# Per-head sums of squares on four column groups of TensorE, squares ahead of a weight split, a spectrum taken in two halves

## The chip, the cores and the metric

One core of one Trainium2 chip. The metric is the device time in microseconds (us) of one execution of the whole program; the profile is one execution taken by the hardware profiler. The engines are called PE (TensorE; PEld is its weight load), ACT (ScalarE), DVE (VectorE), POOL (GpSimd) and SP (which issues the weight DMAs).

## What is computed

The program is a chain of two transformer blocks on 256 tokens (plus 256 context tokens) of width 1024, in float32. The change lies in one layer of it, a mixer that runs neighbourhood attention on eight heads of 64 and a long convolution side by side on the same projection:

```python
def qk_norm(t, gain):
    tf = t.astype(jnp.float32)
    return (tf * lax.rsqrt(jnp.mean(tf * tf, axis=-1, keepdims=True) + RMS_EPS) * gain).astype(t.dtype)
...
def long_conv(u, filt):
    length = u.shape[1]
    uf = jnp.fft.rfft(u.astype(jnp.float32), n=2 * length, axis=1)
    kf = jnp.fft.rfft(filt, n=2 * length, axis=0)
    return jnp.fft.irfft(uf * kf[None], n=2 * length, axis=1)[:, :length]
...
def na_hyena_mixer(h_lat, h_ctx, w_in, w_out, q_gain, k_gain, rpb, conv_w, conv_b,
                   filter_params, d_bias, ctx_out):
    p_lat = h_lat @ w_in
    p_ctx = h_ctx @ w_in
...
    k_c = qk_norm(ka_c, k_gain)
    a_lat = merge_heads(neighbourhood_attention(qk_norm(qa_l, q_gain), qk_norm(ka_l, k_gain), va_l,
                                                k_c, va_c, rpb))
    b_lat = hyena_operator(p_lat[..., 3 * NA_WIDTH:], conv_w, conv_b, filter_params, d_bias)
    o_lat = jnp.concatenate([a_lat, b_lat], axis=-1) @ w_out
```

## The kernel before

Every engine has its own hand-written program, and semaphores (`wait_ge`, `then_inc`) are all that orders them. Activations lie with features on the partitions: `qk1` is eight tiles of 128 features by 512 tokens, tiles 0 to 3 the queries, 4 to 7 the keys, two heads of 64 features in each tile. The large products run in three float16 passes (lines L638 to L640 and L655 to L657): ACT splits each weight block into a high half (`WH`, L1013), DVE computes the low half (`WL`, L1405), two blocks ahead of PE.

Around the change the order is this. `even_v` projects the values in two blocks; after its first block PE turns the product z of the convolution to tokens on partitions (`turn_z`, L858), and ACT copies it back (`copy_z`). While PE does the second block, ACT is free until that block ends, since its next job, the split of the next product's second weight block, waits for the buffer that this block reads. Behind that split ACT squares the eight tiles of `qk1` (`qk_squares`, L1246) and loads the table for square roots.

PE then adds the squares over each head: eight float32 matmuls with a stationary operand of 16 columns add into 16 partitions of one PSUM bank (L874), one partition for each head of queries and of keys. While PE goes on with the first of two spectra (`spectrum(0)`, L866, eight matmuls for the latent tokens), DVE forms mean plus epsilon (L1398) and its reciprocal (L1399), and ACT takes the square root (L1257, `head_root`) between two of the four copies of spectrum results. PE spreads the roots back over the 64 features of each head (L884, eight matmuls through three PSUM banks in turn), DVE multiplies `qk1` by spread and gain (L1715, `qk_ready`), PE does `spectrum(1)` for the context tokens, and the attention starts (scores at L752 and L755). POOL multiplies the spectra with the filter beside the attention (from L1897); its results are needed behind it.

A float32 matmul leaves two pairs of a weight load and a matmul in the trace: eight of them are "x16". Here they are called its two passes. Matmuls whose stationary operand has fewer columns or rows than 128 are issued for a part of the array: the sums of 16 columns for its first 32 columns, the scores of L752 for 64 rows.

Of the kernel before, what the change touches and what calls it, by code (L numbers as in the profile page):

```python
# [20 lines left out]
ACT = mybir.ActivationFunctionType  # L21
ALU = mybir.AluOpType
# [27 lines left out]
def shape_constants():  # L50
    f = np.float32
    eye = np.eye(P, dtype=f)
    rot = np.zeros((P, P), f)
    for i in range(64):
        rot[64 + i, i] = -1.0
        rot[i, 64 + i] = 1.0

    strip = np.zeros((P, 2 * P), f)
    strip[:, 96:128] = 1.0
    for half in range(2):  # L60
        strip[64 * half:64 * half + 64, 224 + 14 + half] = 1.0
    spread = [np.zeros((P, P), f) for _ in range(4)]
    for j in range(4):
        spread[j][32 * j] = 1.0
    mats = np.stack([eye, np.ones((P, P), f), rot, eye[::-1], np.full((P, P), D * EPS / P, f),
                     strip[:, :P], strip[:, P:], *spread], 1)


    head = np.arange(16)[:, None, None]
    head_spread = np.zeros((P, 8, P), f)  # L70
    head_spread[:16] = head == 2 * np.arange(8)[:, None] + np.arange(P) // 64

    n = 2 * SEQ
    t = np.arange(SEQ)
    ang = 2.0 * np.pi * ((t[:, None] * t[None, :]) % n) / n
    cos, sin = np.cos(ang), np.sin(ang)
    nyq = (-1.0) ** t
    cos_n, sin_n = cos.copy(), sin.copy()  # L80
    cos_n[:, 0] = nyq
    sin_n[:, 0] = nyq
    fwd = np.stack([cos, cos_n, sin, sin_n], 0).reshape(4, 2, P, SEQ).transpose(2, 0, 1, 3)
    icos, isin = 2.0 * cos.T / n, 2.0 * sin.T / n
    icos[0] = 1.0 / n
    isin[0] = nyq / n
    inv = np.stack([icos, isin], 0).reshape(2, 2, P, SEQ).transpose(2, 0, 1, 3)


    pos = np.linspace(0.0, 1.0, SEQ, dtype=f)[:, None]  # L90
    w = f(2.0 * math.pi) * np.arange(SEQ, dtype=f)[:, None] / f(SEQ)
    bands = np.linspace(1e-4, 7, 8, dtype=f)
    emb = np.concatenate([pos, np.cos(bands * w), -np.sin(bands * w)], -1).astype(f)
    deltas = np.linspace(math.log(1e-2) / 1.5, math.log(1e-2) / 0.3, HY_W, dtype=f)
    window = np.exp(-pos * np.abs(deltas)).astype(f).reshape(2, P, HY_W).transpose(1, 0, 2)

    col = np.arange(GRID_W)
    start = np.clip(col - WIN_C // 2, 0, GRID_W - WIN_C)  # L100
    seen = (col[None] >= start[:, None]) & (col[None] < start[:, None] + WIN_C)
    seen = np.tile(seen, (2, SEQ // GRID_W))[::-1].astype(f)
    na_mask = np.stack([seen, (1.0 - seen) * f(NEG)], 1)


    dist = np.arange(SEQ - 1, -1, -1)
    large = 16 + (np.log(np.maximum(dist, 1).astype(f) / f(16)) / f(math.log(2048 / 16)) * f(16)).astype(np.int32)
    bucket = np.where(dist < 16, dist, np.minimum(large, REL_BUCKETS - 1))
    onehot = np.zeros((REL_BUCKETS, BOTH), f)
    onehot[bucket, np.arange(SEQ)] = 1.0  # L110
    count = (dist <= 128).astype(f) + (dist % 4 == 0) + (dist % 16 == 0)
    rel_mask = np.zeros((N_HEADS_2, BOTH), f)
    rel_mask[:, SEQ:] = NEG

    rel_mask[:N_HEADS_A, :SEQ] = np.where(count > 0, np.log(np.maximum(count, 1)), NEG)


    inv_f = f(10000.0) ** (-np.arange(64, dtype=f) / f(64))
    ang_r = (t // GRID_W).astype(f)[:, None] * inv_f
    ang_c = (t % GRID_W).astype(f)[:, None] * inv_f  # L120
    rope = np.stack([np.stack([np.tile(fn(a).T, (2, 1)) for fn in (np.cos, np.sin)], 0) for a in (ang_r, ang_c)], 0)
    rope = rope.transpose(2, 0, 1, 3)


    j, i = np.arange(SEQ)[:, None], np.arange(SEQ)[None]
    ret = np.stack([np.abs(i - j), i >= j, j >= i, i + SEQ - j, SEQ - i + j], 0)
    ret = ret.reshape(5, 2, P, SEQ).transpose(2, 0, 1, 3)
    return {n: np.ascontiguousarray(a, dtype=f) for n, a in dict(
        k_mats=mats, k_head_spread=head_spread, k_fwd=fwd, k_inv=inv, k_emb=emb.T, k_window=window, k_na_mask=na_mask,
        k_onehot=onehot, k_rel_mask=rel_mask, k_rope=rope, k_ret=ret).items()}  # L130


def program(nc, io, out):
    ctx = ExitStack()
    with ctx:
# [3 lines left out]
        def sem(name):  # L139
            return ctx.enter_context(nc.semaphore(name))  # L140
# [28 lines left out]
        def area(off, *shape, dt=F32):  # L169
            n = int(np.prod(shape)) // (2 if dt is F16 else 1)  # L170
            a = arena[:, off:off + n]
            if dt is not F32:
                a = a.bitcast(dt)
            if len(shape) == 2:
                return a.rearrange("p (a b) -> p a b", a=shape[0])
            if len(shape) == 3:
                return a.rearrange("p (a b c) -> p a b c", a=shape[0], b=shape[1])
            return a
# [2 lines left out]
        strip = mats[:, 5:7, :].rearrange("p a b -> p (a b)")  # L181
        gather = [strip[:, 96 - 32 * j:96 - 32 * j + P] for j in range(4)]
        spread = [mats[:, 7 + j, :] for j in range(4)]
        head_sum = [strip[:, 238 - 2 * t:254 - 2 * t] for t in range(8)]

        SQ, SQ_first, SQ_mid = area(23040, DC, BOTH), area(0, DC, BOTH), area(13312, DC, BOTH)
        GH, GL = area(0, FC, BOTH, dt=F16), area(FC * SEQ, FC, BOTH, dt=F16)
# [22 lines left out]
        probs, probsT = area(23040, 3, BOTH), area(12288, 2, BOTH)  # L210
        O1 = area(25088, 4, HY_W)
        head_spread = area(12288, 8, P)
        qk_square, head_inv, head_root = area(23040, 8, BOTH), area(22016, BOTH)[0:16], area(22528, BOTH)
        hy_zt, hy_z, hy_x0 = (u1[:, n:n + 4, :] for n in (0, 4, 8))
        hy_xv, hy_tmp = area(27136, 4, BOTH), area(5120, 2, HY_W)
        hy_spec = [[area(27136 + 512 * n, HY_W) for n in range(4)],
# [58 lines left out]
        rz_ready, zh_ready, zl_ready = sem("rz_ready"), sem("zh_ready"), sem("zl_ready")  # L275
        on_sq, on_inv, on_rstd, on_ready = sem("on_sq"), sem("on_inv"), sem("on_rstd"), sem("on_ready")
        mem_loaded, mem_turned, mem_ready = sem("mem_loaded"), sem("mem_turned"), sem("mem_ready")
        roots_clear = sem("roots_clear")
        fin_turned, fin_copied, stored = sem("fin_turned"), sem("fin_copied"), sem("stored")


# [304 lines left out]
        def _(pe):  # L586
# [271 lines left out]
                        ins = turn(PS[:, 4 + t, P * c:P * c + P], hy_z[:, c, P * t:P * t + P], eye)  # L858
                    ins.then_inc(zt_turned, 1)

            def spectrum(s):
                for n in range(4):
                    if s == 1:
                        pe.wait_ge(spec_copied, n + 1)
                    for t in range(2):
                        ins = mm(PS[:, (5, 6, 7, 0)[n], :], dft[:, 2 * (n // 2) + t, P * (n % 2):P * (n % 2) + P],  # L866
                                 hy_zt[:, 2 * s + t, :], start=(t == 0), stop=(t == 1))
                    ins.then_inc(spec_mm, 1)
# [2 lines left out]
            pe.wait_ge(zt_copied, 4)  # L871
            for t in range(8):
                pe.wait_ge(qk_sq, t + 1)
                ins = mm(PS[0:16, 4, :], head_sum[t], qk_square[:, t, :], start=(t == 0), stop=(t == 7))  # L874
            ins.then_inc(qk_ms, 1)
            pe.wait_ge(dft_back, 32)
            pe.wait_ge(units_drained, drained(gi["even_v"]))
            spectrum(0)
            pe.wait_ge(qk_root, 1)
            pe.wait_ge(heads_back, 16)  # L880
            for t in range(8):
                if t >= 3:
                    pe.wait_ge(qk_ready, t - 2)
                mm(PS[:, 1 + t % 3, :], head_spread[:, t, :], head_root[:, :], start=True, stop=True).then_inc(qk_rstd, 1)  # L884
            spectrum(1)
            pe.wait_ge(qk_ready, 8)
            pe.wait_ge(nab_ready, 16)
            pe.wait_ge(spec_copied, 8)
# [122 lines left out]
        def _(act):  # L1011
# [203 lines left out]
            def run(name, **more):  # L1215
                g, after = with_next(name)
                (act_resid if g["kind"] == "resid" else act_gemm)(g, after, **more)
# [28 lines left out]
                    act.activation(qk_square[:, t, :], qk1[:, t, :], ACT.Square).then_inc(qk_sq, 1)  # L1246
                act.activation(warm[:, 1:2], mats[:, 1, 0:1], ACT.Sqrt)

            run("even_v", between={0: copy_z, 1: qk_squares})
            for s in range(2):  # L1250
                for n in range(4):
                    act.wait_ge(spec_mm, 4 * s + n + 1)
                    copy(hy_spec[s][n], PS[:, (5, 6, 7, 0)[n], :]).then_inc(spec_copied, 1)
                    if s == 0 and n == 1:
                        act.wait_ge(qk_inv, 1)
                        act.wait_ge(roots_clear, 1)
                        act.activation(head_root[0:16, :], head_inv[:, :], ACT.Sqrt).then_inc(qk_root, 1)  # L1257
                        act.activation(warm[:, 0:1], mats[:, 1, 0:1], ACT.Exp)
            act_attend(NA)
            for c in range(5):  # L1260
# [124 lines left out]
        def _(dve):  # L1385
# [10 lines left out]
            def inverse(dst, sums, n, done):  # L1396

                link(ts(dst, sums, 1.0 / n, EPS, ALU.mult, ALU.add))  # L1398
                dve.reciprocal(dst, dst).then_inc(done, 1)  # L1399
# [308 lines left out]
            run("even_qk", between={b: lambda b=b: [convolve(n) for n in range(3 * b, 3 * b + 3)] for b in range(4)})  # L1708
            run("even_v")
            dve.wait_ge(qk_ms, 1)  # L1710
            inverse(head_inv[:, :], PS[0:16, 4, :], 64, qk_inv)
            for t in range(8):
                dve.wait_ge(qk_rstd, t + 1)
                gain = col("na_q_gain" if t < 4 else "na_k_gain")
                stt(qk1[:, t, :], qk1[:, t, :], gain, PS[:, 1 + t % 3, :], ALU.mult, ALU.mult).then_inc(qk_ready, 1)  # L1715
            dve_attend(NA)
            for c in range(5):
                if c < 4:
# [110 lines left out]
        def _(pool):  # L1829
# [48 lines left out]
                pool.dma_start(dft_filter[m], io["k_fwd"][:, m]).then_inc(filt_loaded, 16)  # L1878
            pool.dma_start(dft[:, 2:4, :], io["k_fwd"][:, 3]).then_inc(dft_back, 16)
            pool.wait_ge(filt_k, 5)  # L1880
            pool.memset(head_root[:, :], 0.0).then_inc(roots_clear, 1)
            pool.dma_start(idft, io["k_inv"].rearrange("p m t f -> p (m t) f")).then_inc(dft_back, 16)
            pool.wait_ge(gl_done, FC)
            pool.dma_start(head_spread, io["k_head_spread"]).then_inc(heads_back, 16)
# [70 lines left out]
```

## Time and profile before

| | us |
|---|---|
| time, median of three runs | 2648.72 |
| lowest and highest of them | 2646.86, 2650.33 |
| the profiled execution, its own time | 2647.48 |
| its span from first to last instruction | 2645.4 |
| PE busy in that span | 2547.4 (96%) |

The profiled execution lies 1.24 us under the median; 2.08 us of its time lie outside the span. Times in the views below are microseconds from the start of the span, and the stage of the change lies between 559 and 604.

### The profile page before, as it was taken

To read this page: it belongs to the slowest core of one execution; us is meant where nothing else is said; L and a number is where in the kernel's file an instruction comes from. 1 tells how busy PE (TensorE), PEld (TensorE's weight loads), DVE (VectorE), ACT (ScalarE), POOL (GpSimd) and SP (SyncE) were. 2 spreads that over 40 slices of the span, in tenths; PEclk is the share of its full clock that TensorE was granted. 3 is DMA by queue.
4 is the path that set the end of the run, shared out by engine and by line. 5 is a ranking of instruction groups with operands and counts; after the bars stand their busy time and mean duration, and the time that the engine had idled before them with its cause. 6 is when DMAs were issued, how large, how long until landed. Compare 5 with 4: busy or idle time off the path is not lost.

```text
span 2645.4 us, 45206 instructions
## 1 busy us (share of the span) xinstructions
PE 2547.4 (96%) x17871; PEld 1673.6 (63%) x17871; DVE 1354.6 (51%) x1911; ACT 1089.7 (41%) x1610; POOL 246.0 (9%) x236
## 2 busy tenths in 40 slices
PE   7999999999999999999999999999999999989999
PEld 4444444456544444444444568878888888777887
DVE  6556434463465553365432534366656654555664
ACT  6444323244354442354333311344545544444553
POOL 1133000004000000000003100120010010010001
PEclk8999999999999999999999999999999999999999
DMA  9896632320156653356552333148775755333574
GB/s 297 190 214 192 185 97 63 99 80 1 51 157 190 190 170 99 108 180 190 159 153 84 104 101 94 53 137 233 204 203 172 215 161 153 101 108 109 173 213 127
DMA packets 657965, 384.20 MB, mean 145 GB/s; under 512 B 10907, under 2 KB 654336, under 8 KB 657720
## 3 DMA queue, kind: packets, MB, share of 16 engines
q1 hardware_dynamic: 653432, 369.27, 47.9%
q0 software_dynamic: 3840, 11.44, 2.8%
q8 instruction: 86, 1.41, 0.2%
q10 hardware_dynamic: 576, 1.83, 0.2%
q14 instruction: 31, 0.25, 0.0%
HBM read 381.41 MB, written 1.08 MB: 145 GB/s over the span
## 4 chain that ended last, share of the span: by engine, by line
PE 89%; DVE 7%; ACT 2%; issue 1%; SPq 1%; POOL 0%; DMA 0%; ACTq 0%; DVEq 0%; POOLq 0%
PE PS L638 24%; PE PS L639 23%; PE PS L640 23%; PE PS L752 2%; PE PS L657 1%; PE PS L655 1%; PE PS L656 1%; DVE arena L1579 1%; DVE WL L1405 1%; PE PS L778 1%; PE PS L933 1%; PE PS L615 1%; DVE XL L1585 1%; ACT WH L1013 1%; PE PS L598 1%; PE PS L599 1%
## 5 line engine op out<-in xcount | busy, mean ns | idle before, releaser
L638 PE MATMUL PS<-XH,WH 128*128 128x256 f16 (+1 forms) x2912 | 947.9, 326 | 29.8 <-DVE XL L1585 15.9
L639 PE MATMUL PS<-XL,WH 128*128 128x256 f16 (+1 forms) x2912 | 947.3, 325 | 0.0
L640 PE MATMUL PS<-XH,WL 128*128 128x256 f16 (+1 forms) x2912 | 946.7, 325 | 0.0
L1405 DVE SCALAR_TENSOR_TENSOR WL<-W,WH 128x1024 f16<-128x1024 f32 (+1 forms) x520 | 665.1, 1317 | 285.0 <-ACT WH L1013 284.9
L1013 ACT ACTIVATE WH<-W 128x1024 f16<-128x1024 f32 (+1 forms) x520 | 551.0, 1106 | 602.4 <-PE PS L640 500.9
L638 PEld LDWEIGHTS PS<-XH,WH 128*128 128x128 f16 x2912 | 287.6, 99 | 216.7 <-issue 27.8
L640 PEld LDWEIGHTS PS<-XH,WL 128*128 128x128 f16 x2912 | 288.2, 99 | 181.6 <-issue 4.1
L639 PEld LDWEIGHTS PS<-XL,WH 128*128 128x128 f16 x2912 | 287.9, 99 | 171.1 <-issue 3.3
L638 PE MATMUL PS<-arena,WH 128*128 128x256 f16 (+1 forms) x1184 | 379.4, 320 | 1.2 <-DVE WL L1405 1.2
L639 PE MATMUL PS<-arena,WH 128*128 128x256 f16 (+1 forms) x1184 | 379.3, 320 | 0.0
L640 PE MATMUL PS<-arena,WL 128*128 128x256 f16 (+1 forms) x1184 | 379.2, 320 | 0.0
L1061 ACT ACTIVATE arena<-PS 128x512 f32<-128x512 f32 (+1 forms) x132 | 64.5, 488 | 512.9 <-PE PS L640 512.9
L1469 DVE SCALAR_TENSOR_TENSOR arena<-PS,arena 128x512 f32<-128x512 f32 (+1 forms) x132 | 73.6, 558 | 368.3 <-ACT arena L1061 368.3
L1013 ACT ACTIVATE arena<-arena 128x1024 f16<-128x1024 f32 (+4 forms) x292 | 208.1, 753 | 77.3 <-DMA arena<-in_w_mod 51.2
L1839 POOL TENSOR_TENSOR arena<-arena 128x256 f32<-128x256 f32 (+1 forms) x60 | 80.2, 1337 | 1334.1 <-ACT arena L1105 1330.2
L1423 DVE SCALAR_TENSOR_TENSOR arena<-arena 128x1024 f16<-128x1024 f32 x124 | 149.9, 1251 | 41.8 <-ACT arena L1013 41.8
L638 PEld LDWEIGHTS PS<-arena,WH 128*128 128x128 f16 x1184 | 116.0, 98 | 72.8 <-issue 3.6
L640 PEld LDWEIGHTS PS<-arena,WL 128*128 128x128 f16 x1184 | 116.0, 98 | 69.8
L639 PEld LDWEIGHTS PS<-arena,WH 128*128 128x128 f16 x1184 | 116.0, 98 | 69.6 <-issue 0.6
L1484 DVE TENSOR_SCALAR arena<-PS 128x1024 f32<-128x1024 f32 (+2 forms) x44 | 43.2, 982 | 176.6 <-PE PS L640 110.1
L1538 DVE SCALAR_TENSOR_TENSOR X<-PS,modT,X 128x256 f32<-128x256 f32 x80 | 34.1, 479 | 151.9 <-PE PS L640 151.9
L1013 ACT ACTIVATE arena<-PS 128x256 f32<-128x256 f32 (+1 forms) x117 | 49.4, 435 | 148.6 <-PE PS L768 86.0
(242 smaller groups left out, 2357.9 us busy)
## 6 DMA issues: line engine op xcount, KB each, us to landing
arena<-in_w_mod SPq DMA_DIRECT2D x72, 1024.0 KB, 8.4
W<-in_ffn_a_in SPq DMA_DIRECT2D x88, 512.0 KB, 5.1
W<-in_ffn_b_in SPq DMA_DIRECT2D x88, 512.0 KB, 4.7
W<-in_w_ffn_gu SPq DMA_DIRECT2D x88, 512.0 KB, 4.2
W<-in_ret_in SPq DMA_DIRECT2D x48, 512.0 KB, 4.2
W<-in_ffn_a_out SPq DMA_DIRECT2D x32, 704.0 KB, 5.6
W<-in_ffn_b_out SPq DMA_DIRECT2D x32, 704.0 KB, 5.8
W<-in_w_ffn_down SPq DMA_DIRECT2D x32, 704.0 KB, 5.7
```

What stands on the lines that cost most here:

```text
L638: mm(dst, wh, xh, start=(kp == 0 and c == 0), stop=False, skip_group_check=True)
L639: mm(dst, wh, xl, start=False, stop=False, skip_group_check=True)
L640: return mm(dst, wl, xh, start=False, stop=(kp == g["parts"] - 1 and c == kc - 1), skip_group_check=True)
L752: ins = mm(s, q, k, start=(c == 0), stop=(c == len(U["q"]) - 1 and U["bias"] is None), skip_group_check=True)
L1013: return act.activation(dst, src, ACT.Copy, scale=scale)
L1061: act.activation(ffn_s[:, k, 0:T], PS[:, 2 * k, 0:T], ACT.Silu, scale=1.0 / W_SCALE).then_inc(silu_done, 1)
L1405: stt(WL[:, k, t, 0:g["kc"], :], W32[:, k, t, 0:g["kc"], :], W_SCALE, WH[:, k, t, 0:g["kc"], :], ALU.mult, ALU.subtract).then_inc(lo_ready, 1)
L1423: stt(MWL[k][:, t], M32[k][:, :, P * t:P * t + P], W_SCALE, MWH[k][:, t], ALU.mult, ALU.subtract).then_inc(mod_lo, 1)
L1469: stt(ffn_g[:, k, 0:T], PS[:, 2 * k + 1, 0:T], 1.0 / W_SCALE, ffn_s[:, k, 0:T], ALU.mult, ALU.mult)\
L1484: ts(dst, src, g["scale"] / W_SCALE, None, ALU.mult).then_inc(units_drained, 1)
L1538: ins = stt(X[:, c, tok], PS[:, 2 * (u % 2) + t, tok], gate, X[:, c, tok], ALU.mult, ALU.add)
L1839: tt(N["sq"][:, 0, 0:N["T"]], N["sq"][:, 0, 0:N["T"]], N["sq"][:, c, 0:N["T"]], ALU.add).then_inc(added_up, 1)
```

## The change

The sums of one head pair are now 32 columns wide, and matmul t writes the 32 partitions from 32·(t mod 4): four tiles go to four groups of 32 columns of the array, and the second four (the keys) add to the same groups at two other columns. The mean, reciprocal and square root then run over 128 partitions instead of 16 (124 rows of them hold no sum or nothing that is used, and the spread has zeros there), so the clearing of `head_root` by POOL and its semaphore fall away, and `head_root` moves to where the first squares were. ACT does the squares right behind `copy_z`, ahead of the split of the second weight block. The spread uses four banks and stands in two halves, each followed by half of `spectrum(1)`.

```diff
-    head_spread[:16] = head == 2 * np.arange(8)[:, None] + np.arange(P) // 64
+    for tile in range(8):
+        for half in range(2):
+            head_spread[32 * (tile % 4) + 14 + 2 * (tile // 4) + half, tile, 64 * half:64 * half + 64] = 1.0
...
-        head_sum = [strip[:, 238 - 2 * t:254 - 2 * t] for t in range(8)]
+        head_sum = [strip[:, 224 - 2 * (t // 4):256 - 2 * (t // 4)] for t in range(8)]
...
-        qk_square, head_inv, head_root = area(23040, 8, BOTH), area(22016, BOTH)[0:16], area(22528, BOTH)
+        qk_square, head_inv, head_root = area(23040, 8, BOTH), area(22016, BOTH), area(23040, BOTH)
...
-            def spectrum(s):
-                for n in range(4):
+            def spectrum(s, parts=range(4)):
+                for n in parts:
...
-                ins = mm(PS[0:16, 4, :], head_sum[t], qk_square[:, t, :], start=(t == 0), stop=(t == 7))
+                ins = mm(PS[32 * (t % 4):32 * (t % 4) + 32, 4, :], head_sum[t], qk_square[:, t, :], start=(t < 4), stop=(t >= 4),
+                         skip_group_check=True)
...
-            for t in range(8):
-                if t >= 3:
-                    pe.wait_ge(qk_ready, t - 2)
-                mm(PS[:, 1 + t % 3, :], head_spread[:, t, :], head_root[:, :], start=True, stop=True).then_inc(qk_rstd, 1)
-            spectrum(1)
+            for half in range(2):
+                for t in range(4 * half, 4 * half + 4):
+                    if t >= 4:
+                        pe.wait_ge(qk_ready, t - 3)
+                    mm(PS[:, 1 + t % 4, :], head_spread[:, t, :], head_root[:, :], start=True, stop=True).then_inc(qk_rstd, 1)
+                spectrum(1, range(2 * half, 2 * half + 2))
...
-            run("even_v", between={0: copy_z, 1: qk_squares})
+            run("even_v", between={0: lambda: (copy_z(), qk_squares()), 1: lambda: None})
...
-                        act.wait_ge(roots_clear, 1)
-                        act.activation(head_root[0:16, :], head_inv[:, :], ACT.Sqrt).then_inc(qk_root, 1)
+                        act.activation(head_root[:, :], head_inv[:, :], ACT.Sqrt).then_inc(qk_root, 1)
...
-            inverse(head_inv[:, :], PS[0:16, 4, :], 64, qk_inv)
+            inverse(head_inv[:, :], PS[:, 4, :], 64, qk_inv)
...
-                stt(qk1[:, t, :], qk1[:, t, :], gain, PS[:, 1 + t % 3, :], ALU.mult, ALU.mult).then_inc(qk_ready, 1)
+                stt(qk1[:, t, :], qk1[:, t, :], gain, PS[:, 1 + t % 4, :], ALU.mult, ALU.mult).then_inc(qk_ready, 1)
...
-            pool.memset(head_root[:, :], 0.0).then_inc(roots_clear, 1)
```

On ACT, at the end of `even_v`, before: the four copies of z (from PSUM), the second weight split, the squares, the table and its first use, then two spectrum copies and the square root.

```order
L1013 ACTIVATE WH<-W 128x1024 x2
L1013 ACTIVATE arena<-PS 128x512 x4
L1013 ACTIVATE WH<-W 128x1024 x2
L1246 ACTIVATE arena<-arena 128x512 x8
L1247 ACT_TABLE_LOAD
L1247 ACTIVATE warm<-mats 128x1
L1013 ACTIVATE arena<-PS 128x512 x2
L1257 ACTIVATE arena<-arena 16x512
```

The same place in the changed kernel, where the lines of ACT stand one or two further down.

```order
L1015 ACTIVATE WH<-W 128x1024 x2
L1015 ACTIVATE arena<-PS 128x512 x4
L1248 ACTIVATE arena<-arena 128x512 x8
L1249 ACT_TABLE_LOAD
L1249 ACTIVATE warm<-mats 128x1
L1015 ACTIVATE WH<-W 128x1024 x2
L1015 ACTIVATE arena<-PS 128x512 x2
L1258 ACTIVATE arena<-arena 128x512
```

The squares, the table load and its first use stand ahead of the second weight split (`WH`), and the square root covers 128 partitions.

On PE, from the last matmul of `even_v` to the first scores, before, with what each waits for.

```order
L657 MATMUL PS<-WH,XL 128x256
L874 MATMUL PS<-arena,mats 16x512 [waits qk_sq,zt_copied]
L874 MATMUL PS<-arena,mats 16x512 [waits qk_sq] x7
L866 MATMUL PS<-arena 128x512 [waits units_drained,dft_back]
L866 MATMUL PS<-arena 128x512 x7
L884 MATMUL PS<-arena 128x512 [waits heads_back,qk_root]
L884 MATMUL PS<-arena 128x512 x2
L884 MATMUL PS<-arena 128x512 [waits qk_ready] x5
L866 MATMUL PS<-arena 128x512 [waits spec_copied]
...
L752 MATMUL PS<-arena 128x512 [waits spec_copied,nab_ready,qk_ready]
```

The same place in the changed kernel.

```order
L657 MATMUL PS<-WH,XL 128x256
L874 MATMUL PS<-arena,mats 32x512 [waits qk_sq,zt_copied]
L874 MATMUL PS<-arena,mats 32x512 [waits qk_sq] x7
L866 MATMUL PS<-arena 128x512 [waits units_drained,dft_back]
L866 MATMUL PS<-arena 128x512 x7
L886 MATMUL PS<-arena 128x512 [waits heads_back,qk_root]
L886 MATMUL PS<-arena 128x512 x3
L866 MATMUL PS<-arena 128x512 [waits spec_copied]
...
L886 MATMUL PS<-arena 128x512 [waits qk_ready] x4
L866 MATMUL PS<-arena 128x512 [waits spec_copied]
...
L752 MATMUL PS<-arena 128x512 [waits spec_copied,nab_ready,qk_ready]
```

The count of matmuls is the same; the second four spreads now stand between the two halves of the second spectrum.

## Rows read from the trace of the kernel before

**Rows 1.** The page: the span, and each engine's busy time in it.

```profile
span 2645.4 us, 45206 instructions
PE 2547.4 (96%) x17871; PEld 1673.6 (63%) x17871; DVE 1354.6 (51%) x1911; ACT 1089.7 (41%) x1610; POOL 246.0 (9%) x236
```

**Rows 2.** Chain of waits, 556 to 612: start, us, engine and line.

```profile
574.73 7.03 PE PS L874 x16
...
588.82 6.87 PE PS L884 x16
595.68 6.88 PE PS L866 x16
602.59 0.60 ACT arena L1013
```

**Rows 3.** Timeline of PE: start, us, form, count, idle before and its releaser.

```profile
571.75 0.27 PE L657 MATMUL PS<-WH,XL 128*128 128x256 f16 x1
574.73 7.03 PE L874 MATMUL PS<-arena,mats 128*16 128x512 f32 x16 [2.70 <-ACT arena L1246]
581.68 7.13 PE L866 MATMUL PS<-arena 128*128 128x512 f32 x16
...
603.33 1.09 PE L752 MATMUL PS<-arena 64*128 64x512 f32 x2 [0.78 <-ACT arena L1013]
604.35 0.70 PE L755 MATMUL PS<-arena,mats 128*128 128x256 f32 x2
604.98 1.12 PE L752 MATMUL PS<-arena 64*128 64x512 f32 x2
```

**Rows 4.** Timeline of PE's weight loads for the sums, third and last of sixteen.

```profile
575.16 0.09 PEld L874 LDWEIGHTS PS<-arena,mats 128*16 128x16 f32 x1 [0.34 <-ACT arena L1246]
...
580.73 0.10 PEld L874 LDWEIGHTS PS<-arena,mats 128*16 128x16 f32 x1 [0.33 <-issue]
```

**Rows 5.** Timeline of ACT, from the first weight split to the square root.

```profile
559.83 2.00 ACT L1013 ACTIVATE WH<-W 128x1024 f16<-128x1024 f32 x2 [6.36 <-PE PS L657]
561.74 2.04 ACT L1013 ACTIVATE arena<-PS 128x512 f32<-128x512 f32 x4
572.06 2.00 ACT L1013 ACTIVATE WH<-W 128x1024 f16<-128x1024 f32 x2 [8.28 <-PE PS L657]
573.97 4.25 ACT L1246 ACTIVATE arena<-arena 128x512 f32<-128x512 f32 x8
578.24 1.28 ACT L1247 ACT_TABLE_LOAD   x1
...
585.91 0.61 ACT L1257 ACTIVATE arena<-arena 16x512 f32<-16x512 f32 x1
```

**Rows 6.** Timeline of DVE over the same stretch.

```profile
573.20 2.35 DVE L1405 SCALAR_TENSOR_TENSOR WL<-W,WH 128x1024 f16<-128x1024 f32 x2
581.79 0.68 DVE L1398 TENSOR_SCALAR arena<-PS 16x512 f32<-16x512 f32 x1 [6.24 <-PE PS L874]
582.50 3.34 DVE L1399 RECIPROCAL arena<-arena 16x512 f32<-16x512 f32 x1
```

**Rows 7.** Line L1399 alone: ns (least, median, most), first and last start, forms.

```profile
L1399 DVE RECIPROCAL inv<-inv x4: 1753/1753/1754, 1686.0 to 1756.5; 128x256 f32<-128x256 f32 x4
```

**Rows 8.** Windows: busy of PE, PEld, DVE, ACT, POOL; granted clock, DMA share, GB/s.

```profile
574.70:581.70 7.00, 6.97 (x17) 1.49 (x17) 0.85 (x1) 5.00 (x9) 0.00 (x0) 1.00 0.53 152
640.00:656.00 16.00, 16.00 (x102) 12.09 (x100) 6.74 (x23) 7.91 (x23) 0.00 (x0) 1.00 0.00 1
693.00:694.00 1.00, 1.00 (x4) 0.36 (x3) 0.00 (x0) 0.00 (x0) 0.00 (x0) 0.50 0.00 0
```

**Rows 9.** Timeline of PE around 692, where the granted clock changes.

```profile
692.71 0.59 PE L638 MATMUL PS<-XH,WH 128*128 128x512 f16 x1 [2.98 <-issue]
...
696.05 0.38 PE L640 MATMUL PS<-XH,WL 128*128 128x512 f16 x1
696.26 0.38 PE L638 MATMUL PS<-XH,WH 128*128 128x512 f16 x1
```

More of the change, by code:

```diff
@@ L66, in shape_constants @@
                      strip[:, :P], strip[:, P:], *spread], 1)
-    head = np.arange(16)[:, None, None]
     head_spread = np.zeros((P, 8, P), f)
-    head_spread[:16] = head == 2 * np.arange(8)[:, None] + np.arange(P) // 64
+    for tile in range(8):
+        for half in range(2):
+            head_spread[32 * (tile % 4) + 14 + 2 * (tile // 4) + half, tile, 64 * half:64 * half + 64] = 1.0
     n = 2 * SEQ
@@ L277, in program @@
         mem_loaded, mem_turned, mem_ready = sem("mem_loaded"), sem("mem_turned"), sem("mem_ready")
-        roots_clear = sem("roots_clear")
         fin_turned, fin_copied, stored = sem("fin_turned"), sem("fin_copied"), sem("stored")
```

## Prediction

> **What bounds the kernel now.** I read the page first: PE is busy 96% of the span [rows 1], so a change pays what it takes off PE's own sequence, and what another engine gains pays nothing by itself. Next the chain of waits over the stage [rows 2, 3]: from 574.73 on it runs on PE without a break through sums, first spectrum, spread and second spectrum, about 7 us each, and then 0.60 us through an ACT copy into the attention. The timeline of PE shows two gaps [rows 3]: 2.70 us ahead of the sums, released by the squares (L1246), and 0.78 us ahead of the first scores, released by the last spectrum copy (L1013). The timelines of ACT and DVE say why the first gap is there and what is queued behind it [rows 5, 6]. So two things in this stage can be shortened: the first gap, and the sums.
>
> **The squares ahead of the split.** The last matmul of `even_v` starts at 571.75 [rows 3]. ACT then splits a weight block (572.06, 2.00 us) and only then squares, from 573.97 [rows 5]; PE waits for the first square. Before that split ACT stands idle for 8.28 us [rows 5]. Moved ahead of it, squares, table load and first use follow the copies of z, which end at 561.74 + 2.04 = 563.78; squares 4.25 and table 1.28 end them at 569.31 [rows 5], and the table's first use is a single column. That leaves over 2 us to 572.06, so the split starts when it did and the moved work costs nothing. If that cover were gone, the split would start late, and behind it DVE's low half and then the inverse, which is queued behind that half on DVE. The gap of 2.70 us goes.
>
> **The sums.** Third to last weight load are 13 steps in 580.73 - 575.16 = 5.57 us [rows 4], so a pass takes a slot of 0.4285 us. Sixteen make 6.86 us; from 574.73 to the spectrum at 581.68 [rows 3] it is 6.95, so the step back to a full-width matmul costs 0.09. No row shows two matmuls on different column groups, so the cost is bounded. From above: no overlap, 16 slots, 6.86. From below: four matmuls at once, twice two slots, 1.71. Between them I take the order of the program: in every row passes start in it. The second pass of a matmul uses the same 32 columns as its first and cannot start before that has streamed; the next matmul stands behind it and uses other columns, so its first pass can start beside it. Each matmul then adds one slot: 8 + 1 slots, 3.86 us, nearer to the lower row than to the upper. If a weight load (0.10 us [rows 4]) is not taken ahead and shows at each of the seven steps, it is 4.56.
>
> **The step into column groups.** It was hidden in the gap, and now stands on the path. The nearest rows are the attention's [rows 3]: from L755 (full width) to L752 (64 rows) 604.98 - 604.35 = 0.63 us, of which two slots of 256 columns are 0.43; the step costs 0.20. The other way it is 604.35 - 603.33 - 0.86 = 0.16. I take 0.20. The Trainium skill (TensorEngine Tiling (Array Packing), section Tiling Modes, key properties) says that changing the tiling mode drains the engine; that speaks against this change, and the trace agrees with the 0.16 and 0.20 us above; without the drain the gain would be 0.20 us more.
>
> **The sum.** Before, from the start of the last matmul of `even_v` to that of the spectrum, 581.68 - 571.75 = 9.93 us. After: that matmul's own slot 0.11 (half the 0.21 us between two float16 starts of 512 columns [rows 9]), 0.20, 3.86 and 0.09, together 4.26. Gain 9.93 - 4.26 = 5.67 us; 4.97 with the weight loads showing.
>
> **Mean, reciprocal and root over 128 partitions.** Cost nothing: a reciprocal of 256 columns takes 1.75 us over 128 partitions [rows 7], one of 512 takes 3.34 over 16 [rows 6], so columns set it. What is late next is this chain. The last pass of the sums would start at 571.75 + 0.31 + 8 x 0.4285 = 575.49 and its result follow 0.6 us after (sixteen passes take 7.03 [rows 3], 15 slots of it between starts), at 576.1; DVE's weight half ends at 573.20 + 2.35 = 575.55, just earlier. Mean and reciprocal take 581.79 to 585.84 [rows 6], 4.05 us, to 580.2; the root 0.61 [rows 5], to 580.9. PE wants it behind the first spectrum, at 576.01 + 16 slots = 582.87. The cover is 2.0 us, as before: 586.52 [rows 5] against 581.68 + 6.86 = 588.54.
>
> **The spread in halves, POOL.** The spread before lasts 6.87 us for sixteen slots [rows 2], so its three banks never held it up, and a fourth bank gains nothing. The same 32 passes stand in another order; the first half of the second spectrum is copied earlier, but the scores still wait for its last copy, so the 0.78 us stay. Dropping POOL's clearing gains nothing: it stands long before this stage. POOL's multiplications start with the last matmul of the second spectrum as before, move with PE, and are done before 640, while PE goes on with the attention past 656 [rows 8].
>
> Behind the stage PE stays the bound, and all waits there are relative to it, so I expect the gain to reach the end. Against the profiled execution's own 2647.48 us it gives 2641.81; the median of the runs is 1.24 us above that execution, and by it the time is 2643.05. I forecast 2643.0. A measurement of this kernel can tell about 0.2%, 5.3 us, from no change, so the forecast lies just beyond that line.
>
> One thing is not in the sum. After PE's 2.98 us wait at 692.71 the granted clock is 0.50, the lower of its two levels (1.2 of 2.4 GHz) [rows 8, 9]; the eight matmuls from 692.71 to 696.05 take 3.34 us instead of 8 x 0.21 = 1.7, a loss of 1.6. After the 2.70 us wait removed here the clock stayed at 1.00 in this execution. Where another execution loses there, the gain is up to 1.6 us more; a shifted wait elsewhere can take as much back. I leave it at nothing and keep 1.6 us either way in mind for the range.
>
> **Rivals.**
> - *All four groups at once.* The second pass of a matmul does not hold up the next matmul, and the sums take 1.71 us: gain 9.93 - 0.40 - 1.71 = 7.82, time 2640.9. Then the spectrum would start at 573.86, the values are stored by 573.20, the root is ready at 575.55 + 4.05 + 0.68 = 580.3 and PE wants it at 580.7: still hidden, barely. For it: nothing in the data ties the groups together. Against: passes start in order in every row. Chance 0.20. The Trainium skill (TensorE: Matmul & The Clock Gate, Part 3, Packing small matmuls) has matmuls on different column groups starting about 4 ns apart, three of them 2.38 times as fast as in turn, and says that starts keep program order; no run here shows it yet; 6.86 / 2.38 is 2.9 us, a gain of 6.6, as an estimate from that page.
> - *No overlap.* The groups only divide the work and each pass still takes a slot: gain 9.93 - 0.40 - 6.86 = 2.67, the gap alone, time 2646.05. For it: no row shows any two float32 passes overlapping. Chance 0.16.
> - *The change does not do what it says*: the sums cost a drain at each change of group (0.16 to 0.20 us, eight times or more), or the root comes late, and under 2 us are left, 2646.7 or more. Chance 0.07.
> - *The clock falls*, slower than before. If work on a quarter of the array let the granted clock go to 1.2 GHz through sums, spectra and spread, the 20.9 us from 581.68 to 602.59 [rows 2, 3] and the 3.86 us of sums would double: 24.8 more, 5.67 less, 2667.8. A stretch at half clock costs what it takes at full, so it decides from 5.67 us of work on, and beyond 0.2% from 11 us. Against it: sums on 16 columns kept 1.00 for 7 us [rows 8]. Chance 0.05.
>
> **Numbers.** Forecast with its two sizes 0.52, all at once 0.20, no overlap 0.16, little left 0.07, slower 0.05. The forecast's own range is 2642 to 2644.5. Over all cases: from 2640.2 (all at once, with some clock regained) to 2646.8 (no overlap, with some lost), which leaves out the last two cases. Of the forecast's 0.52, 0.31 lies beyond 5.3 us; with all-at-once faster is 0.51; the rest of it, no overlap and little left make 0.44; slower 0.05.
>
> **What would show it.** The gap ahead of L874 gone and its first pass some 0.3 us behind the last start of `even_v`: the squares. Passes of L874 starting in pairs, one slot between pairs, the last about 3.4 us behind the first: the overlap in program order; four starts together would be the first rival, sixteen even steps the second. The first spectrum starting near 576.0. No gap ahead of L886, and 0.78 us still ahead of the first scores. Wrong it would be if weight loads hold up each pass, or if a gap of a microsecond or more appears ahead of the spread.

## The result, and the profile after

The changed kernel took 2638.02 us (median of five runs, 2636.21 to 2646.25), the kernel before in the same comparison 2648.72 (2646.7 to 2651.0). The ratio is 0.9965 with a 95% interval of 0.9954 to 0.9977: 9.3 us less, between 6.1 and 12.2. A ratio here is estimated from the fast executions alone and is not the quotient of two medians, which lie 10.70 us apart. The forecast of 2643.0 and its range, 2640.2 to 2646.8, are missed; the change gained more.

The profiled execution is the slowest of the five, 2646.25 us, so its span must be read by stages. The page of the changed kernel, the lines that answer to [rows 1]:

```profile
span 2644.2 us, 45204 instructions
PE 2542.3 (96%) x17871; PEld 1670.3 (63%) x17871; DVE 1354.2 (51%) x1911; ACT 1089.7 (41%) x1610; POOL 245.5 (9%) x235
```

The timeline of PE over the changed stage, from the last matmul of `even_v` to the first scores; it answers to [rows 2, 3].

```profile
579.15 0.27 PE L657 MATMUL PS<-WH,XL 128*128 128x256 f16 x1
579.35 1.92 PE L874 MATMUL PS<-arena,mats 128*32 128x512 f32 x16
581.21 7.13 PE L866 MATMUL PS<-arena 128*128 128x512 f32 x16
588.18 3.60 PE L886 MATMUL PS<-arena 128*128 128x512 f32 x8
591.61 3.60 PE L866 MATMUL PS<-arena 128*128 128x512 f32 x8
595.04 3.60 PE L886 MATMUL PS<-arena 128*128 128x512 f32 x8
598.48 3.60 PE L866 MATMUL PS<-arena 128*128 128x512 f32 x8
602.85 1.09 PE L752 MATMUL PS<-arena 64*128 64x512 f32 x2 [0.78 <-ACT arena L1015]
```

The wait of 2.70 us is gone, and the sixteen passes of the sums take 1.92 us in all. From the last start of `even_v` to the first scores it is 602.85 - 579.15 = 23.70 us; before it was 603.33 - 571.75 = 31.58 [rows 3]. Below, this distance is called the stage; it is 7.88 us shorter.

But `even_v` ended 7.40 us later than before, ahead of anything that the change touches. The waits of PE between 150 and 200 in this execution name the place; the kernel before, as first profiled, has no wait of PE there:

```profile
PE PS L598 <- DVE arena L1424: 4.3, 2, 3.3
PE PS L638 <- DVE WL L1406: 1.1, 1, 1.1
```

The numbers are the sum of the waits in us, how many they are, and the longest. Their chain leads back to a modulation weight that took 16.47 us to land (the page of the kernel before has a median of 8.4 us for these loads):

```profile
165.03 16.47 DMA arena<-in_w_mod
```

The two waits make 5.4 us. The clock adds to them: from 183 to 193 it was 0.50, with PE busy for 6.81 us, where the kernel before had 1.00; half clock costs half of that work, 3.4 us as an estimate. That is 8.8 us at this place; until 150 this execution had been 1.5 us ahead (the same matmul starts at 148.75 here and at 150.21 before).

### The profile page after: what moved, and what is told of

The parts are those of the page before. It is cut to its first block, busy times and chain, and to the rows that moved or that the text cites. A ratio compares the mean times of both kernels' runs of the same rounds, so it can differ in the third digit from the quotient of the medians.

```text
span 2644.2 us, 45204 instructions
## 1 busy us (share of the span) xinstructions
PE 2542.3 (96%) x17871; PEld 1670.3 (63%) x17871; DVE 1354.2 (51%) x1911; ACT 1089.7 (41%) x1610; POOL 245.5 (9%) x235
## 4 chain that ended last, share of the span: by engine, by line
PE 86%; DVE 7%; DMA 2%; ACT 2%; issue 1%; SPq 1%; POOL 0%; ACTq 0%; DVEq 0%; POOLq 0%
PE PS L638 23%; PE PS L639 23%; PE PS L640 23%; DMA arena<-in_w_mod 2%; PE PS L752 2%; DVE WL L1406 2%; PE PS L657 1%; PE PS L655 1%; PE PS L656 1%; PE PS L778 1%; DVE arena L1580 1%; PE PS L935 1%; PE PS L615 1%; ACT WH L1015 1%; PE PS L755 1%
```

## The experiments

The first two columns of the table are the comparison by time (ratio to the kernel before, 95% interval), the third is the profile's stage. Where the first two are blank, the kernel was executed once. Each run has its edit, its expectation as written before it ran, and what it showed below.

| kernel | ratio | interval | stage, us |
|---|---|---|---|
| r1_after_again | 0.9954 | 0.9937 to 0.9971 | 23.70 |
| r2_squares_only | 0.9982 | 0.9966 to 0.9998 | 28.82 |
| r3_groups_only | 0.9992 | 0.9969 to 1.0014 | 29.15 |
| r4_no_halves | 0.9967 | 0.9944 to 0.9991 | 23.71 |
| r5_same_group_next | | | 23.72 |
| r6_groups_0101 | | | 23.71 |
| r7_norm_groups | 0.9937 | 0.9914 to 0.9960 | 23.70 |
| r8_before_again | | | 33.16 |
| r9_gap_filled | 0.9999 | 0.9983 to 1.0015 | 31.50 |
| r10_before_third | | | 33.27 |
| r11_before_fourth | | | 31.58 |

**r1_after_again**: the changed kernel, no edit.

> The changed kernel once more. From the last matmul of even_v to the first scores the profiled execution took 23.70 us instead of 31.58, a gain of 7.88, but it also lost 7.4 us ahead of that stage, where PE waited for a modulation weight near 185. Theory 1, that loss is a late transfer of one execution and no part of the change: the stage is again 23.7, the loss is gone, ratio near 0.9970 (7.9 us less). Theory 2, the change gains more than its stage, through the clock: stage 23.7 and a ratio of 0.9965 or less. Theory 3, the change itself delays that transfer: the loss near 185 is there again.

Median 2639.52 against 2649.77, by the ratio 12.2 us less (7.7 to 16.7), and the stage is 23.70 again. The ratio fits theory 2 better than theory 1 but does not decide between them: this interval and the first both hold the 7.88 us of the stage, and r4_no_halves below, with the same stage, has 0.9967. The late weight came again in this profile (PE waited 4.1 us at L598 there), as theory 3 has it; but r8 below, the kernel before, has it too.

**r2_squares_only**, on the kernel before:

```diff
-            run("even_v", between={0: copy_z, 1: qk_squares})
+            run("even_v", between={0: lambda: (copy_z(), qk_squares()), 1: lambda: None})
```

> The kernel before with the squares moved ahead of the weight split and nothing else. Theory 1, only the gap of 2.70 us goes: stage 31.58 - 2.67 = 28.9 us, sixteen even slots of sums, ratio 0.9990. Theory 2, the gap also cost clock in some executions: the same stage, and 3 to 4.3 us less in time, ratio 0.9984 to 0.9988.

The stage is 28.82, 2.76 us less, as both theories have it; in time it is 4.8 us less (0.5 to 9.0), which cannot tell the two apart. PE's timeline shows the sums 0.20 us behind the last start and the spectrum sixteen slots on:

```profile
583.52 0.27 PE L657 MATMUL PS<-WH,XL 128*128 128x256 f16 x1
583.72 7.04 PE L874 MATMUL PS<-arena,mats 128*16 128x512 f32 x16
590.69 7.13 PE L866 MATMUL PS<-arena 128*128 128x512 f32 x16
```

**r3_groups_only**, on the changed kernel:

```diff
-            run("even_v", between={0: lambda: (copy_z(), qk_squares()), 1: lambda: None})
+            run("even_v", between={0: copy_z, 1: qk_squares})
```

> The changed kernel with the squares back behind the weight split. Theory 1, sums on four groups are faster than ACT makes squares: the gap ahead of the first sum stays at 2.7 us, the sums then go at the pace of the squares (0.53 us each), the last ends one matmul (0.86 us) behind the last square, spectrum 7.6 us behind the last start of even_v instead of 9.93; stage 29.3 us, gain 2.3. With r2 that is 5.0 of the 7.9 us, so that the two edits are worth more together than apart. Theory 2, they add up: a gain of 5.2, stage 26.4.

Theory 1 holds: stage 29.15, 2.43 us less. In time the interval (0.9969 to 1.0014) includes 1, so the profile decides. The gap is there, and behind it the sums go at ACT's pace: the weight loads of one matmul (a pair) follow those of the one before after 0.52 us, each released by a square. PE, then PEld:

```profile
570.89 0.27 PE L657 MATMUL PS<-WH,XL 128*128 128x256 f16 x1
573.87 4.59 PE L874 MATMUL PS<-arena,mats 128*32 128x512 f32 x16 [2.71 <-ACT arena L1248]
```

```profile
574.30 0.14 PEld L874 LDWEIGHTS PS<-arena,mats 128*32 128x32 f32 x2 [0.32 <-ACT arena L1248]
574.82 0.14 PEld L874 LDWEIGHTS PS<-arena,mats 128*32 128x32 f32 x2 [0.38 <-ACT arena L1248]
```

Apart the two edits shorten the stage by 2.76 and 2.43 us, together by 7.88: the squares must be done before fast sums pay in full.

**r4_no_halves**, on the changed kernel:

```diff
-            for half in range(2):
-                for t in range(4 * half, 4 * half + 4):
-                    if t >= 4:
-                        pe.wait_ge(qk_ready, t - 3)
-                    mm(PS[:, 1 + t % 4, :], head_spread[:, t, :], head_root[:, :], start=True, stop=True).then_inc(qk_rstd, 1)
-                spectrum(1, range(2 * half, 2 * half + 2))
+            for t in range(8):
+                if t >= 4:
+                    pe.wait_ge(qk_ready, t - 3)
+                mm(PS[:, 1 + t % 4, :], head_spread[:, t, :], head_root[:, :], start=True, stop=True).then_inc(qk_rstd, 1)
+            spectrum(1)
```

> The changed kernel with all eight spreads ahead of the whole second spectrum (four banks kept). Theory 1, the halves gain nothing, since the three banks never held up the spread and the scores wait for the same last copy: stage 23.7 us, within 0.2 of the changed kernel. Theory 2, with the spectrum earlier the spread would wait for DVE's multiplications and the halves hide that: stage longer by 0.5 us or more, with gaps ahead of the spread.

Stage 23.71: the halves gain nothing, and no gap stands ahead of the spread (L885 here) without them:

```profile
583.83 7.13 PE L866 MATMUL PS<-arena 128*128 128x512 f32 x16
590.80 7.03 PE L885 MATMUL PS<-arena 128*128 128x512 f32 x16
```

**r5_same_group_next** and **r6_groups_0101**, on the changed kernel: the order of the eight sums, nothing else.

```diff
-            for t in range(8):
+            for t in (0, 4, 1, 5, 2, 6, 3, 7):
```

```diff
-            for t in range(8):
+            for t in (0, 1, 4, 5, 2, 3, 6, 7):
```

> The changed kernel with the eight sums in the order 0, 4, 1, 5, 2, 6, 3, 7, so that two matmuls on the same column group stand next to each other. Theory 1, matmuls on different groups pass only when nothing ahead is blocked: a matmul whose group is busy holds up all behind it, so tile 4 waits two slots for tile 0 and tile 1 starts with it: 10 slots of 0.43 us, 4.3 us from first sum to spectrum's start (plus the step of 0.14). Theory 2, each group has its own queue and later matmuls overtake a blocked one: 4 slots as in the changed kernel, 1.86 us. Theory 3, what was forecast, a slot for each matmul and program order of passes: 9 to 16 slots here too, but then the changed kernel would not show 4.

> The same with the order 0, 1, 4, 5, 2, 3, 6, 7, groups 0 1 0 1 2 3 2 3. Theory 1 (a blocked matmul holds up all behind it): tiles 4 and 5 start at slot 2, tiles 2 and 3 beside them, 6 and 7 at slot 4: 6 slots, 2.6 us and the step. Theory 2 (own queues): 4 slots, 1.86 us.

Theory 2 in both: the order makes no difference. The windows of r5_same_group_next, one slot of 0.43 us each, for L874 alone (PE with its number of passes in flight, PEld, clock, DMA share, GB/s); then line L874 of both runs, r5 first (ns: least, median, most; first and last start):

```profile
571.63:572.06 0.43, 0.34 (x4) 0.18 (x8) 1.00 0.00 0
572.06:572.49 0.43, 0.43 (x8) 0.15 (x4) 1.00 0.00 0
572.49:572.92 0.43, 0.43 (x8) 0.15 (x4) 1.00 0.00 0
572.92:573.35 0.43, 0.43 (x8) 0.00 (x0) 1.00 0.00 0
```

```profile
L874 PE MATMUL PS<-arena,mats x16: 592/592/617, 571.7 to 573.1; 128*32 128x512 f32 x16
```

```profile
L874 PE MATMUL PS<-arena,mats x16: 592/592/617, 575.3 to 576.7; 128*32 128x512 f32 x16
```

Four passes start in the first slot, four more in each of the next three (a pass is seen for 0.59 us, so a window also counts the four of the slot before). The rows do not name the tiles, but the count decides: the sixteen passes are four for each group, and passes on the same columns start one slot apart [rows 4], so four slots suffice only if all four groups start in the first. Tile 4, which stands second in the program, must wait two slots for tile 0's columns, and tiles 1 to 3 overtake it.

**r7_norm_groups**, the changed kernel with the norms' sums (L615, the weights `strip[:, 96:128]` are 32 columns of ones) on column groups too:

```diff
-                        ins = mm(PS[:, BANK_N, 0:q], gather[j], N["sq"][:, c, q * j:q * j + q], start=False,
-                                 stop=(c == DC - 1 and j == 3), skip_group_check=True)
+                        ins = mm(PS[32 * j:32 * j + 32, BANK_N, 0:q], strip[:, 96:128], N["sq"][:, c, q * j:q * j + q], start=False,
+                                 stop=(c == DC - 1), skip_group_check=True)
```

> The changed kernel, and in all twelve norms too the sums of squares on four column groups: the four matmuls of a chunk, each of 128 columns of weights with 32 of them filled, become matmuls of 32 columns on groups 0 to 3. In the last norm of the changed kernel the square of the last chunk ends at 2632.10 and the reciprocal starts near 2633.2, 1.1 us later. Theory 1, the four start at once and the weight loads (0.19 us each, 16 in a norm's end) shrink: 0.5 to 0.8 us less in each of ten to twelve norms, 5 to 9 us in all, ratio to the kernel before 0.9935 to 0.995. Theory 2, the step into and out of column groups (0.20 and 0.14 us) takes most of it back: at most 2 us, ratio as of the changed kernel.

This fits theory 1: 16.7 us less than the kernel before (10.6 to 22.8), median 2634.14, the fastest version here by its ratio. Its interval overlaps that of the changed kernel, and the two were not compared with each other, so the time alone does not exclude theory 2. The last norm shows the mechanism. In the changed kernel, the last square on ACT, and the reciprocal on DVE:

```profile
2631.68 0.42 ACT L1107 ACTIVATE arena<-X 128x256 f32<-128x256 f32 x1 [3.19 <-DVE X L1539]
```

```profile
2633.29 0.56 DVE L1563 RECIPROCAL inv<-PS 128x64 f32<-128x64 f32 x1 [1.65 <-PE PS L615]
```

and in r7_norm_groups the square, the four sums of that chunk, and the reciprocal:

```profile
2613.27 0.42 ACT L1107 ACTIVATE arena<-X 128x256 f32<-128x256 f32 x1 [3.18 <-DVE X L1539]
```

```profile
2613.74 0.32 PE L615 MATMUL PS<-arena,mats 128*32 128x64 f32 x8 [0.54 <-ACT arena L1107]
```

```profile
2614.13 0.56 DVE L1563 RECIPROCAL inv<-PS 128x64 f32<-128x64 f32 x1 [0.89 <-PE PS L615]
```

From the square's end to the reciprocal it was 2633.29 - 2632.10 = 1.19 us and is 2614.13 - 2613.69 = 0.44, 0.75 us less, where theory 1 has 0.5 to 0.8. How much of it comes from shorter weight loads and how much from four groups at once, this run does not separate.

**r8_before_again, r10_before_third, r11_before_fourth**: the kernel before, no edit.

> The kernel before once more, for a second profile of it. Theory 1, the gain lies in the stage alone: 31.58 us from the last matmul of even_v to the first scores, clock 1.00 behind the gap, and from there to the end within what the other profiles show (2037.8 to 2042.1 us). Theory 2, the gap costs clock in most executions: granted clock near 0.50 behind it and a stage 1 to 2 us longer.

> The kernel before once more, a third profile. Theory 1, the half clock behind the gap in the second was an exception: stage 31.6 us. Theory 2, it comes in a good part of executions: stage 31.6 or up to 33.2 us, with the granted clock at 0.50 in the longer one.

> The kernel before, a fourth profile, with the same two expectations: stage 31.6 us at clock 1.00, or up to 33.2 us with the clock at 0.50 behind the gap.

Two of the four profiles of the kernel before have the longer stage, 33.16 and 33.27 us, at half clock behind the gap; the first and the fourth have 31.58 with the clock at 1.00. PE and the granted clock in r10_before_third (columns of the second as in [rows 8]):

```profile
576.21 8.72 PE L874 MATMUL PS<-arena,mats 128*16 128x512 f32 x16 [2.70 <-ACT arena L1246]
584.87 5.42 PE L866 MATMUL PS<-arena 128*128 128x512 f32 x12
```

```profile
577.20:578.20 1.00, 1.00 (x2) 0.15 (x1) 0.00 (x0) 1.00 (x3) 0.00 (x0) 0.50 0.69 168
578.20:579.20 1.00, 1.00 (x3) 0.18 (x2) 0.00 (x0) 1.00 (x3) 0.00 (x0) 0.50 1.03 303
```

The wait is the same 2.70 us as in the first profile, but the sums take 8.72 us instead of 7.03 [rows 3]. And r8_before_again has the late weight (waits of PE between 150 and 200), so it is not the change that brings it:

```profile
PE PS L598 <- DVE arena L1423: 4.9, 2, 3.9
```

**r9_gap_filled**, on the kernel before:

```diff
             pe.wait_ge(zt_copied, 4)
+            for _ in range(6):
+                mm(PS[:, 5, 0:SEQ], ones, mats[:, 0:2, :].rearrange("p a b -> p (a b)"), start=True, stop=True, skip_group_check=True)
```

> The kernel before with six extra matmuls (float32, 256 columns, into a bank that is free there, their result is not used) in the gap ahead of the sums, 6 x 0.43 = 2.6 us of work in place of the wait of 2.70. Theory 1, only the wait itself costs: stage 31.6 us and the time of the kernel before in every execution. Theory 2, the gap costs clock in some executions of the kernel before (stage 33.16 us in its second profile): with the gap filled the granted clock stays at 1.00 and the stage at 31.6 us; in time 0 to 1.6 us less, too little for the interval of this comparison, so the profile decides.

The gap holds work (L873 here), and the clock of gap and sums is 1.00:

```profile
581.78:584.55 2.77, 2.75 (x14) 2.09 (x12) 2.57 (x3) 2.57 (x4) 0.00 (x0) 1.00 0.00 0
584.55:591.52 6.97, 6.97 (x16) 1.47 (x16) 0.92 (x1) 5.07 (x9) 0.00 (x0) 1.00 0.55 150
```

The stage is 613.17 - 581.67 = 31.50. The time, 0.9999 (0.9983 to 1.0015), says nothing, as was expected; and since half of the profiles of the kernel before keep the clock without any filling, one profile that keeps it agrees with theory 2 and proves nothing.

## Why the prediction was wrong

**The step that failed** is the size of the sums: "Each matmul then adds one slot: 8 + 1 slots, 3.86 us". They took four slots, 579.35 to 581.21, or 1.86 us with the step back to full width. The step before it in the argument, that the next matmul stands behind the second pass of the one ahead and so starts no earlier, was taken from matmuls that all used the same columns. Weight loads of the changed kernel (its PEld timeline) show eight loads within 0.16 us and then four a slot:

```profile
579.35 0.16 PEld L874 LDWEIGHTS PS<-arena,mats 128*32 128x32 f32 x8 [0.21 <-issue]
579.81 0.13 PEld L874 LDWEIGHTS PS<-arena,mats 128*32 128x32 f32 x4 [0.30 <-issue]
580.24 0.13 PEld L874 LDWEIGHTS PS<-arena,mats 128*32 128x32 f32 x4 [0.30 <-issue]
```

Both passes of all four groups are loaded at once; a pass waits for its own columns only, and r5 and r6 show that it does so whatever stands between. What came is the first rival: it gave 7.82 us for the stage, the profiles show 7.88. Of what the Trainium skill (TensorE: Matmul & The Clock Gate, Part 3, Packing small matmuls) states, the near-simultaneous starts agree with the changed kernel's trace, where four passes are in flight in a window that opens 0.01 us behind the first start and lasts 0.04 us; that starts keep program order does not hold for these float32 passes in r5_same_group_next, and the measurement decides. Its 2.38 times for three groups stands beside 4 times for four groups here, 16 passes in 4 slots.

```profile
579.36:579.40 0.04, 0.04 (x4) 0.04 (x8) 1.00 0.00 0
```

**The clock**, put at nothing with 1.6 us either way, is the second term that was mis-sized. The gap cost 1.58 and 1.69 us of clock in two of four profiles of the kernel before, 0.8 us on the mean of the four. Without the gap it did not come: the stage is 23.70 to 23.72 us in all six profiles that have both edits (after, r1, r4 to r7). The range had room for this: its lower end, 2640.2, lies 0.7 us below four groups at once (2640.9), though the prediction named 1.6. It had none for what follows; 2638.02 lies 2.2 us below it.

**From the scores to the end.** The four profiles of the kernel before agree there: 2041.86 to 2042.19 us. The changed kernel and its reordered versions (after, r1, r4, r5, r6) have 2041.35, 2040.27, 2037.82, 2039.46 and 2037.58, on average 2.7 us less, though no instruction there is changed. One place of it can be seen: the 2.98 us wait ahead of `even_out`. It was followed by half clock in all four profiles of the kernel before (the first in [rows 9]), and still in two of these five, after and r5. After first, then r1_after_again, where it was not:

```profile
692.23 0.58 PE L638 MATMUL PS<-XH,WH 128*128 128x512 f16 x1 [2.98 <-issue]
692.61 0.63 PE L639 MATMUL PS<-XL,WH 128*128 128x512 f16 x1
```

```profile
693.71 0.38 PE L638 MATMUL PS<-XH,WH 128*128 128x512 f16 x1 [2.98 <-issue]
693.93 0.38 PE L639 MATMUL PS<-XL,WH 128*128 128x512 f16 x1
```

In r1 the matmuls follow at 0.22 us from the start, in the first profile at about 0.42 (eight in 3.34 us [rows 9]). Stage 7.88, clock behind the gap 0.8 and this 2.7 make 11.4 us as an estimate from single executions; it lies inside the intervals of the changed kernel (6.1 to 12.2 and 7.7 to 16.7). Whether the shorter stage changes how often such waits end at half clock, or whether these five executions were lucky, is not settled, and the cause of the 2.7 us stays open: r2 and r9, which have the old sums, show 2039.16 and 2040.23 there, r3 2041.46, and r9 kept full clock behind the same 2.98 us wait.

**What held.** The squares' move cost nothing: ACT ended the table's first use 2.6 us before the split, which started when PE freed the buffer. The changed kernel's ACT (answers to [rows 5]):

```profile
571.05 4.28 ACT L1248 ACTIVATE arena<-arena 128x512 f32<-128x512 f32 x8
575.34 1.28 ACT L1249 ACT_TABLE_LOAD   x1
576.64 0.20 ACT L1249 ACTIVATE warm<-mats 128x1 f32<-128x1 f32 x1
579.46 2.00 ACT L1015 ACTIVATE WH<-W 128x1024 f16<-128x1024 f32 x2 [2.62 <-PE PS L657]
...
586.97 0.63 ACT L1258 ACTIVATE arena<-arena 128x512 f32<-128x512 f32 x1 [1.43 <-DVE arena L1400]
```

The step into column groups: the first sum starts 0.20 us behind the last start of `even_v`, of which 0.11 are that matmul's slot, so 0.09 instead of the 0.20 taken from the attention's rows. Mean, reciprocal and root over 128 partitions take as long as over 16: 0.68, 3.35 and 0.63 us against 0.68, 3.34 and 0.61. (Of the 128, sixteen hold sums that are used, four in each group; the other 112, not 124 as the description of the change has it, meet zeros in the spread.) What was to be late next is late next: the mean waits behind DVE's weight half, and the root ends at 587.60, while the first spectrum ends at 581.21 + 6.86 = 588.07, so 0.47 us of cover are left where the rival had 0.4. DVE (answers to [rows 6]):

```profile
580.60 2.35 DVE L1406 SCALAR_TENSOR_TENSOR WL<-W,WH 128x1024 f16<-128x1024 f32 x2
582.87 0.68 DVE L1399 TENSOR_SCALAR arena<-PS 128x512 f32<-128x512 f32 x1
583.59 3.35 DVE L1400 RECIPROCAL arena<-arena 128x512 f32<-128x512 f32 x1
```

The halves and the fourth bank gain nothing (r4), and the 0.78 us ahead of the scores stay.

## What to carry to other kernels

Where several matmuls use at most 32 columns of the stationary operand, try their results on partitions 0, 32, 64 and 96: here float32 ones ran four at once, in all three orders that were run. The inputs must then be ready, or the engine that makes them sets the pace (r3). When a resource is split, do not carry the order seen on the whole over to its parts; price both and let the range hold the better one together with the other gains. A short wait of PE costs more than its length in those executions where the clock falls behind it, and one profile cannot tell how often.

## What the runs showed of the hardware

Float32 matmuls of 32 columns on different column groups overtake one that waits for its columns: 16 passes in 4 slots of 0.43 us in three different orders. The same wait of 2.70 us left the granted clock at 1.00 in two executions of the kernel before and was followed by 0.50 in two others, at a cost of 1.6 to 1.7 us. In one execution a load of a modulation weight landed after 16.47 us, and PE waited 4.3 us at L598; waits at that line, of 1.6 to 6.3 us, stand in the profiles of after, r1, r2, r4, r8 and r9, with the old stage and the new, and not in the other seven. What makes the load late in some executions is not known.
